# Attention's splits on ScalarE and VectorE alone, with the meta weights split one step earlier

### What does this kernel compute?

```python
def stick_breaking_attention(q, k, v):          # 16 heads of 64
    ...
        zlog = jnp.einsum('bqhd,bkhd->bhqk', qi, kp) * scale
        log_beta = jax.nn.log_sigmoid(zlog)
        log_keep = jnp.where(valid, log_beta - zlog, 0.0)
        after = lax.cumsum(log_keep, axis=3, reverse=True) - log_keep
        w = jnp.where(valid, jnp.exp(log_beta + after), 0.0)
        return jnp.einsum('bhqk,bkhd->bqhd', w, vp)
...
        proj = xn @ w_in[l]                     # z, xbc, dt, q, k, v
        ...
        y_ssd = ssd_mixer(...)                  # ends in an RMS norm
        y_sb = rms_norm(stick_breaking_attention(q, k, v).reshape(Bsz, L, SB_WIDTH), sb_norm_g[l])
        mix = jnp.concatenate([y_ssd, y_sb], axis=-1) @ w_out[l]
```

### What does the change do?

`split_weights(n)` moves from the start of VectorE's step n + 2 to its step n + 1, behind the splits of the scanned rows and ahead of the norm chunk, the weight split and the sum of squares; `split_values` moves with it. GpSimd's loop becomes one semaphore increment: the two early weight blocks, the last two and the low halves of the norm chunks are made by ScalarE and VectorE, in the instructions that they already use for the other blocks (one scaled copy and one scalar_tensor_tensor), or by a subtraction on VectorE. `BY_POOL` is renamed `BY_PRELUDE`.

```diff
             @block.gpsimd
             def _(pool):
-                def cut(b, part):
...
-                for b in (2, 3):
-                    for part in range(3):
-                        cut(b, part)
-                for k in range(NORMED_EARLY):
-                    low(k)
-                for k in range(NORMED_EARLY, DB):
-                    low(k)
-                for s in range(SLOTS):
...
+                nc.gpsimd.sem_inc(Lo.step, 2 * SLOTS)
...
                 def weight_high(b):
                     w = b % SLOTS
-                    act.wait_ge(L.landed[w], 16 * (b // SLOTS + 1))
+                    if b < QKV_B + EARLY:
+                        act.wait_ge(L.landed[w], 16 * (b // SLOTS + 1))
+                    else:
+                        act.wait_ge(Lo.landed[b - QKV_B - EARLY], 16)
                     act.wait_ge(s_lin, NT * (b - SLOTS + 1))
...
+                weight_high(2)
                 place(4)
                 place(5)
+                weight_high(3)
...
-                    if s % NT == 0 and s // NT + BY_POOL < QKV_B + EARLY:
-                        weight_high(s // NT + BY_POOL)
+                    if s % NT == 0 and s < STEPS:
+                        weight_high(s // NT + BY_PRELUDE)
...
                     if s < STEPS and ATT[s].p and ATT[s].i == 4:
                         square(ATT[s].p - 1)
+                weight_high(QKV_B + EARLY + 1)
...
                 def weight_low(b):
                     w = b % SLOTS
-                    dve.wait_ge(s_bhi, b - BY_POOL + 1)
-                    nc.vector.scalar_tensor_tensor(L.lo[:, w, :], L.raw[:, w, :], WSCALE, L.hi[:, w, :], ALU.mult, ALU.subtract).then_inc(L.cut, 1)
+                    dve.wait_ge(s_bhi, b - SLOTS + 1)
+                    cut = L.cut if b < QKV_B + EARLY else Lo.cut
+                    nc.vector.scalar_tensor_tensor(L.lo[:, w, :], L.raw[:, w, :], WSCALE, L.hi[:, w, :], ALU.mult, ALU.subtract).then_inc(cut, 1)
...
+                def chunk_low(k):
+                    dve.wait_ge(N.used, k + 1)
+                    nc.vector.tensor_tensor(N.lo[:, k, 0:N.width], N.src[:, k, 0:N.width], N.hi[:, k, 0:N.width], ALU.subtract).then_inc(N.cut, 1)
...
+                weight_low(2)
                 low(4)
                 low(5)
+                weight_low(3)
                 dve.wait_ge(s_yroot, 1)
                 for k in range(NORMED_EARLY):
                     norm_chunk(k)
+                for k in range(NORMED_EARLY - 1):
+                    chunk_low(k)
...
                 for s in range(STEPS + LAG):
                     if s >= STEPS:
-                        split_weights(s - LAG)
+                        if s == STEPS:
+                            split_weights(s - 1)
                         continue
-                    if ATT[s].i == LAG:
-                        split_values(ATT[s].p)
-                    if s >= LAG:
-                        split_weights(s - LAG)
                     scan(s, 0)
                     scan(s, 1)
...
                     if ATT[s].i == 0:
                         values_low(ATT[s].p)
+                    if ATT[s].i == 1:
+                        split_values(ATT[s].p)
+                    if s >= 1:
+                        split_weights(s - 1)
                     if s in NORMED_AT:
                         norm_chunk(NORMED_AT[s])
-                    if s % NT == 0 and s // NT + BY_POOL < QKV_B + EARLY:
-                        weight_low(s // NT + BY_POOL)
+                    if s == 0:
+                        chunk_low(NORMED_EARLY - 1)
+                    if s - 2 in NORMED_AT:
+                        chunk_low(NORMED_AT[s - 2])
+                    if s % NT == 0:
+                        weight_low(s // NT + BY_PRELUDE)
                     p = ATT[s].p - 1
                     if p >= 1 and ATT[s].i == 6:
                         add_square(p)
+                weight_low(QKV_B + EARLY + 1)
```

More of the change, by code:

```diff
@@ L1017 @@
 MSTACK = 6 * META
-BY_POOL = 4
+BY_PRELUDE = 4
 PASSES = (0, 0), (0, 1), (1, 0)
@@ L1169, in turn_values @@
                     sp.dma_start_transpose(vt[:, p % 2, :, :], sent[:, e % SENT_SLOTS, :]).then_inc(landed(e)[0], 16)
-                for b in range(SLOTS, SLOTS + BY_POOL):
+                for b in range(SLOTS, SLOTS + BY_PRELUDE):
                     load(b)
@@ L1178, in _ @@
                         turn_values(ATT[s].p)
-                    if s % NT == 0 and s // NT + BY_POOL < QKV_B + EARLY:
-                        load(s // NT + BY_POOL + SLOTS)
+                    if s % NT == 0 and s // NT + BY_PRELUDE < QKV_B + EARLY:
+                        load(s // NT + BY_PRELUDE + SLOTS)
             @block.gpsimd
             def _(pool):
-                def cut(b, part):
[L1185 to L1196, removed]
@@ L1198, in low @@
-                def low(k):
-                    pool.wait_ge(N.used, k + 1)
-                    nc.gpsimd.tensor_tensor(N.lo[:, k, 0:N.width], N.src[:, k, 0:N.width], N.hi[:, k, 0:N.width], ALU.subtract).then_inc(N.cut, 1)
-                for b in (2, 3):
-                    for part in range(3):
-                        cut(b, part)
-                for k in range(NORMED_EARLY):
-                    low(k)
-                for k in range(NORMED_EARLY, DB):
-                    low(k)
-                for s in range(SLOTS):
[L1210 to L1217, removed]
+                nc.gpsimd.sem_inc(Lo.step, 2 * SLOTS)
```

### What did one profiled run look like?

One profiled execution on the slowest core, in us unless ns is written; L12 is line 12 of the kernel. 1 busy time (PEld: TensorE's weight loads), 2 busy tenths in 40 slices (PEclk: granted clock), 3 DMA queues, 4 the chain that ended last, 5 costly groups with the idle time before them and its releaser, 6 DMA issues. The chain is left out here.

```text
span 2318.8 us, 44629 instructions
## 1 busy us (share of the span) xinstructions
PE 2204.9 (95%) x18332; PEld 1409.9 (61%) x18332; DVE 1588.0 (68%) x2016; ACT 1032.7 (45%) x1883; POOL 608.3 (26%) x379
## 2 busy tenths in 40 slices
PE   7999999899999899899999999999999999999997
PEld 4666665565555566566666664458544445588846
DVE  7876888988888755787777773256788494246544
ACT  3226765667667643424444443245544232224221
POOL 3555762100000220073333331000256442001060
PEclk9999999999999999999999999999999999989998
DMA  3113213676676632111111113326333612032422
GB/s 130 46 55 102 76 62 83 119 126 134 131 128 129 111 123 81 43 49 48 55 56 56 55 62 114 102 83 213 111 109 113 197 55 82 24 102 76 155 60 73
DMA packets 279377, 216.24 MB, mean 93 GB/s; under 512 B 194752, under 2 KB 245120, under 8 KB 277776
## 3 DMA queue, kind: packets, MB, share of 16 engines
q1 hardware_dynamic: 279184, 213.51, 33.9%
HBM read 145.77 MB, written 25.76 MB: 74 GB/s over the span
## 5 line engine op out<-in xcount | busy, mean ns | idle before, releaser
L1535 DVE TENSOR_TENSOR_SCAN att_left<-att_left,att_unseen_prefix 16x16 f32<-16x16 f32 (+5 forms) x144 | 177.9, 1272 | 26.2 <-ACT att_left L1349 24.4
L2928 PE MATMUL ps<-second_x_hi,whi_z 128*128 128x512 f16 (+1 forms) x480 | 179.1, 373 | 2.5 <-DVE second_x_lo L1756 1.4
L1234 PE MATMUL ps<-x_hi,whi_z 128*128 128x348 f16 x560 | 176.9, 316 | 4.7 <-DVE att_q L1466 4.7
L2929 PE MATMUL ps<-second_x_lo,whi_z 128*128 128x512 f16 (+1 forms) x480 | 178.8, 373 | 0.0
L2930 PE MATMUL ps<-second_x_hi,wlo_z 128*128 128x512 f16 (+1 forms) x480 | 178.7, 372 | 0.0
L1236 PE MATMUL ps<-x_hi,wlo_z 128*128 128x348 f16 x560 | 175.8, 314 | 0.0
L1235 PE MATMUL ps<-x_lo,whi_z 128*128 128x348 f16 x560 | 175.7, 314 | 0.0
L1369 ACT ACTIVATE att_left_split<-att_left 128x256 f16<-128x256 f32 (+7 forms) x128 | 87.2, 681 | 128.4 <-DVE att_left L1535 118.2
L2231 PE MATMUL ps<-x_lo,whi_z 128*128 128x342 f16 x432 | 133.2, 308 | 0.0
L2230 PE MATMUL ps<-x_hi,whi_z 128*128 128x342 f16 x432 | 132.9, 308 | 0.0
L2232 PE MATMUL ps<-x_hi,wlo_z 128*128 128x342 f16 x432 | 132.7, 307 | 0.0
(11 more groups left out here) (657 smaller groups left out, 6446.2 us busy)
## 6 DMA issues: line engine op xcount, KB each, us to landing
wraw_z<-in_w_second SPq DMA_DIRECT2D x30, 512.0 KB, 3.6
wraw_z<-in_w_up SPq DMA_DIRECT2D x26, 512.0 KB, 3.6
wraw_z<-in_w_qkv SPq DMA_DIRECT2D x24, 512.0 KB, 4.5
wraw_z<-in_w_down SPq DMA_DIRECT2D x20, 512.0 KB, 3.6
raw_down<-in_w_down SPq DMA_DIRECT2D x20, 512.0 KB, 3.8
seg<-dt_a_sums SPq DMA_DIRECT2D x18, 512.0 KB, 5.3
wraw_z<-in_w_up SPq DMA_DIRECT2D x36, 256.0 KB, 3.7
second_work<-parked_units SPq DMA_DIRECT2D x7, 1280.0 KB, 6.3
```

What stands on the lines that cost most here:

```text
L1234: nc.tensor.matmul(lin_ps(g), hi, xhi, start=(kb == 0), stop=False)
L1535: nc.vector.tensor_tensor_scan(x, x, unseen, 1.0, ALU.mult, ALU.max).then_inc(s_scan, 1)
L2928: nc.tensor.matmul(out, hi, xhi, start=(j == 0), stop=False)
L2929: nc.tensor.matmul(out, hi, xlo, start=False, stop=False)
```

### How long did it take before?

| | |
|---|---|
| median of three runs | 2318.95 us |
| the profiled execution, its own time | 2320.57 us |
| its span in the profile | 2318.8 us |
| granted TensorE clock, mean | 0.983 |
| TensorE, VectorE, ScalarE, GpSimd busy | 95%, 68%, 45%, 26% |
| first and last product with meta weights (L1289) | 383.8 and 810.5 us |

### What happened to the run time?

Change in run time: +0.17%.

The changed kernel takes 2322.31 us (median of 20 runs, 2317.98 to 2325.52). Beside the kernel before in the same comparison, 2318.13 us, the ratio is 1.0017 with a 95% interval of 1.0011 to 1.0023: slower by 3.9 us (2.6 to 5.3). The ratio leaves out two slow executions of the kernel before, of 2838.64 and 5633.92 us. The changed kernel's profiled execution took 2323.54 us, with a span of 2321.8 us.

A forecast was written before the change was run, and what follows sets the result against it. The prediction took the closed loop of ScalarE and VectorE, not TensorE, to bound attention. It summed -2 + 5 - 0.5 + 1 to about 3 us slower, 2322 us, with a range of 2310 to 2329.

The forecast's parts named there:

- its three cases: Whole kernel against the one before: faster by over 0.2%, chance 0.27; within 0.2%, 0.38; slower, 0.35.
- TensorE does not set the pace of attention: Attention, about 384 to 811 us: ScalarE and VectorE form a closed loop that TensorE follows with slack.
- the moved split takes away most of the 22.6 us: Attention: the meta split ahead of the weight split can remove most of TensorE's 22.6 us waits without moving the end.
- VectorE would idle behind the moved split: Attention's weight and norm-chunk steps: VectorE idles about 0.35 us until ScalarE's meta halves end, about 5 us in all.
- GpSimd's subtractions on VectorE come out even: Attention loop: six subtractions cost VectorE 7.5 us; five or six times 1.4 us comes back from its undisturbed work.
- The end: End of attention: last output block split after the last store, against some 1.3 us of GpSimd's hold-up; 1 us more.
- The 2 us from earlier transposes: Attention: earlier products free the transposes' buffers, for which ScalarE waits 10.2 us; 2 us given back.
- its main term: Attention: VectorE idling for ScalarE's meta halves in weight and norm-chunk steps, about 5 us slower.
- -2, 5, -0.5 and 1: Attention, in us: earlier transposes, VectorE idling for meta halves, GpSimd's subtractions moved to VectorE, last output block's split at the end.

### Why was the prediction right?

The forecast was 3 us slower, 2322 us, and the likeliest of its three cases, within 0.2% of the kernel before (0.38), is the one that came: 0.17% slower.

The main cause of the 3.9 us is the moved meta split. With that part alone the kernel took 2322.11 us, 0.15% above the kernel before; with all of the change but that part it took 2318.37 us, level with it. VectorE now waits for ScalarE's high halves of the meta weights where it used to cut a weight block or a norm chunk meanwhile: 0.30 us in one step of each of eight pairs of heads, and 0.26 to 0.46 us in three of the steps with norm chunks, 3.6 us in the profile of that run. This wait in a pair's seventh step stands in all three kernels with the moved split and in none of the three without it.

- That TensorE does not set the pace of attention, though its waits name the meta split, held. In the changed kernel these waits fell from 22.6 to 12.4 us, and the kernel was slower; TensorE waited at other products instead, for ScalarE's stores 10.7 us instead of 5.6. What is taken out of TensorE's waits is not on the path while VectorE and ScalarE wait for each other (ScalarE 112.4 us for the scan) and hardly for TensorE.
- That the moved split takes away most of the 22.6 us did not hold: with the order alone the waits fell only to 19.8 us, and with all of the change but the order to 19.0; both together gave 12.4. Why it takes both is open.
- That VectorE would idle behind the moved split, put at 0.35 us in one or two weight steps of each pair and in the norm steps, 5 us in all, held in kind and was a little too large: 0.30 us, in one weight step of a pair and not in two, 3.6 us.
- That GpSimd's subtractions on VectorE come out even held. With the old order and all else of the change, the first two pairs, which have all of the norm chunks inside the loop, took 114.43 us against 114.42. VectorE's 1024-wide split, 2.77 us beside GpSimd's subtraction, took 1.22 us in the changed kernel, and the subtraction that VectorE does itself takes 1.24. The Trainium skill's page "SBUF — State Buffer", section "Who interferes with whom", says that an instruction of VectorE with two inputs in SBUF contends with one of GpSimd that reads SBUF, and calls the ports that they share an exclusive lock, for which the order of issue decides who blocks. The trace of the kernel before agrees: GpSimd's subtraction began at 464.19 us, during a split of VectorE's, and took 2.88 us (to 467.07) instead of 2.17; VectorE's next split, begun at 465.39, ended at 468.16, 1.09 us behind it, where the same split takes 1.20 undisturbed.
- The end was mis-sized in one of its two halves. It was put at 2.3 us for the last block, less 1.3 us that GpSimd's work had cost there, 1 us more. The block did cost 2.3 us (the gap to the next stage is 3.28 us instead of 1.00), but GpSimd had cost 2.7 us in the last pair some 20 us earlier, where it held up two scans and two splits, and the prediction had looked only at the end. With the end blocks alone taken from GpSimd the kernel took 2318.14 us, a ratio of 0.9997.
- The 2 us from earlier transposes did not come: ScalarE waited 13.6 us for them instead of 10.2, and 11.0 with the order alone. Where these waits fall differs from one profile to the next, so no cost is read from them either.

So the sum was right by its main term, but that it came so close is in part luck. Its terms, -2, 5, -0.5 and 1, add to 3.5 and not 3, and the -0.5 stands for what its text calls even. Measured, they are about 0, 3.6, 0 and -0.7 us (0.03% below the kernel before, by the ratio), 2.9 together: errors of up to 2 us in both directions that nearly cancel. My first reading of the result, that the gap of 3.28 us at the end was the cause, was wrong: it is a large difference at one place, but VectorE's faster scans and splits some 20 us before pay for it.

What stays open is the rest: single steps move by up to 2 us with the transposes from one execution to the next, as much as the terms in question.

### What carries over to other kernels?

A wait on the busiest engine is worth its time only if the engines that it waits for would not be late anyway; look at who waits for whom in the loop, and whether the loop closes without it. When a short operation that needs another engine's result is moved ahead of a long one that needs nothing, the long one no longer covers the other engine's latency: compare, in the timeline, the end of the producer with the start of the operation that is to be passed. And a large difference between two traces need not be the cause: follow it backwards, and do each part alone.

### What did the runs show of the hardware?

GpSimd's elementwise work slowed VectorE's scans as well as its splits: two scans of 1040 columns took 6.58 us beside GpSimd's subtraction and scaling of a 128x1024 block, and 4.54 us without. The two engines took turns: VectorE's first scan ended at 785.68 us, GpSimd's subtraction, begun during it, at 787.60, the second scan at 789.78, GpSimd's scaling at 790.62 and VectorE's next split at 791.69. GpSimd's subtraction took 4.01 us there, against 1.22 us for the step that replaces it on VectorE. Moving such work onto VectorE cost nothing on balance: in the same order of work, two pairs of heads took 114.43 us with the subtractions on VectorE, and 114.42 with them on GpSimd.
